# Where the transposes and router products of a token tile stand between output projection and routing

## The edit

Between the steps q = 1 and q = 2 of a tile's output projection TensorE now takes transposes: in tile 0 those of the first half of the last tile (its columns 0 to 511, complete once the first column half of the projection is added), in tiles 1 to 3 those of the tile before. The router's products of tile i - 1 follow right behind tile i. Behind the last tile there remain the router's products of tile 2, those of the last tile's first half, the transposes of its second half and their products. Since bank 4 and 5 are now used in another order, `tr_order` is new; the last tile's first half has buffers of its own (`hT3`), and the squares go to PSUM instead of the buffer that `hT3` took. On ScalarE the squares and the scaling of the tile before now stand ahead of a tile's evacuations, and the last tile's scaling and store (`h2_out(NT - 1)`) stand behind the copy of the logits.

```diff
--- before.py
+++ after.py
@@ -109,7 +109,7 @@
         sg = at("sg", [P, FF], f32, 40)
         hid = at("hid", [P, FF], f32, 41)
         hidT = at("hidT", [P, 2, P], f32, 42)
-        dump1 = at("dump1", [P, D], f32, Z + 20)
+        hT3 = [at(f"hT3_{h}", [P, 4, P], f32r, Z + 20 + 2 * h) for h in range(2)]
         y_g = at("y_g", [P, 2, NT, D], f32, Z + 36)
 
         raw_pre = [at(f"raw_pre{s}", [P, 1024], f32, raw0 + 4 * s) for s in range(SPLIT)]
@@ -125,7 +125,9 @@
 
             return PP * p + (2 * k if k < 4 else 8 + 2 * (k - 4)) + g
 
-        bank = [ctx.enter_context(nc.psum_tensor(f"bank{i}", [P, 512], f32)) for i in range(6)]
+        low, mid = [ctx.enter_context(nc.psum_tensor(n, [P, 1024], f32)) for n in ("low", "mid")]
+        bank = [v[:, c:c + 512] for v in (low, mid) for c in (0, 512)]
+        bank += [ctx.enter_context(nc.psum_tensor(f"bank{i}", [P, 512], f32)) for i in (4, 5)]
         wide = ctx.enter_context(nc.psum_tensor("wide", [P, 1024], f32))
         bank += [wide[:, 0:512], wide[:, 512:1024]]
 
@@ -198,7 +200,15 @@
 
         def tr_order(n, i, half):
 
+            if n == 2:
+                return 8 * n + ((7 * half) if i == NT - 1 else 1 + 2 * i + half)
             return 8 * n + (NT * half + i if n == 1 else 2 * i + half)
+
+        def tr_dst(n, i, half, low):
+
+            if n == 2 and i == NT - 1 and half == 0:
+                return hT3[low][:, :, :]
+            return (hT_lo if low else hT_hi)[:, 4 * half:4 * half + 4, i * P:(i + 1) * P]
 
         def tiles(cols):
 
@@ -339,7 +349,7 @@
                 if n == 24:
                     sp.wait_ge(pe_steps, STEPS * PRE)
                 if n == 32:
-                    sp.wait_ge(h_ok, 2 * NT)
+                    sp.wait_ge(h_ok, 2 * NT + 1)
                     sp.dma_start(gain[:, :], gains[2].partition_broadcast(P)).then_inc(gain_in, 16)
                     sp.wait_ge(lgT_ps, 1)
                 if n == 33:
@@ -485,13 +495,13 @@
 
             def squares(n, i):
                 ge(act, sumsq, 4 * n + i)
-                act.activation((dump, dump1, wide)[n][:, :], x[:, i, :], ACT.Square, accum_out=ss[:, 4 * n + i:4 * n + i + 1]).then_inc(sumsq, 1)
+                act.activation((dump, low if i else mid, wide)[n][:, :], x[:, i, :], ACT.Square, accum_out=ss[:, 4 * n + i:4 * n + i + 1]).then_inc(sumsq, 1)
 
             def tr_evac(n, i, half):
 
                 m = tr_order(n, i, half)
                 act.wait_ge(tr_ps, m + 1)
-                act.activation(hT_hi[:, 4 * half:4 * half + 4, i * P:(i + 1) * P],
+                act.activation(tr_dst(n, i, half, 0),
                                bank[4 + m % 2][:, :].rearrange("p (k q) -> p k q", k=4), ACT.Copy).then_inc(tr_hi, 1)
 
             for i in range(NT):
@@ -606,20 +616,20 @@
                 act.wait_ge(h2_ok, i + 1)
                 act.dma_start(h2_d[i * P:(i + 1) * P], h2[:, i, :]).then_inc(h2_st, 16)
 
-            act.wait_ge(x_add, 5)
-            squares(1, 0)
-            for i in range(NT):
-                if i + 1 < NT:
-                    act.wait_ge(x_add, 6 + i)
-                    squares(1, i + 1)
-                for half in range(2):
-                    tr_evac(2, i, half)
-                if i >= 1:
+            for i in range(NT):
+                act.wait_ge(x_add, NT + 1 + i)
+                squares(1, i)
+                if i == 0:
+                    tr_evac(2, NT - 1, 0)
+                else:
                     h2_out(i - 1)
-            h2_out(NT - 1)
-
+                if i < NT - 1:
+                    for half in range(2):
+                        tr_evac(2, i, half)
+            tr_evac(2, NT - 1, 1)
             act.wait_ge(lgT_ps, 1)
             act.activation(lgT, bank[7], ACT.Copy).then_inc(lgT_ok, 1)
+            h2_out(NT - 1)
             act.wait_ge(ex_in, 1)
             act.activation(rt[:, 160:176], rt[:, 144:160], ACT.Exp).then_inc(ex_ok, 1)
             act.wait_ge(ex_in, 2)
@@ -691,10 +701,9 @@
 
             def tr_lo_of(n, i, half):
                 m = tr_order(n, i, half)
-                dst = slice(4 * half, 4 * half + 4), slice(i * P, (i + 1) * P)
                 dve.wait_ge(tr_hi, m + 1)
-                dve.tensor_tensor(hT_lo[:, dst[0], dst[1]], bank[4 + m % 2][:, :].rearrange("p (k q) -> p k q", k=4),
-                                  hT_hi[:, dst[0], dst[1]].bitcast(f32), ALU.subtract).then_inc(tr_lo, 1)
+                dve.tensor_tensor(tr_dst(n, i, half, 1), bank[4 + m % 2][:, :].rearrange("p (k q) -> p k q", k=4),
+                                  tr_dst(n, i, half, 0).bitcast(f32), ALU.subtract).then_inc(tr_lo, 1)
 
             def norm(n, i, dst):
                 dve.scalar_tensor_tensor(out=dst, in0=x[:, i, :], scalar=rstd[:, 4 * n + i:4 * n + i + 1], in1=gain[:, :] if n else wide[:, :],
@@ -828,15 +837,17 @@
             dve.wait_ge(wr_hi_ok, 1)
             dve.tensor_tensor(wrs[:, :, 64:128], wr[:, :, :], wrs[:, :, 0:64].bitcast(f32), ALU.subtract).then_inc(wr_lo_ok, 1)
             dve.wait_ge(gain_in, 32)
+            dve.wait_ge(x_add, NT)
+            dve.tensor_tensor(h2[:, NT - 1, 0:512], x[:, NT - 1, 0:512], gain[:, 0:512], ALU.mult).then_inc(h_ok, 1)
             for i in range(NT):
                 add_out(1, i)
                 dve.wait_ge(x_add, NT + i + 1)
-                dve.tensor_tensor(h2[:, i, :], x[:, i, :], gain[:, :], ALU.mult).then_inc(h_ok, 1)
-                if i >= 1:
-                    for half in range(2):
-                        tr_lo_of(2, i - 1, half)
-            for half in range(2):
-                tr_lo_of(2, NT - 1, half)
+                c = slice(512 if i == NT - 1 else 0, D)
+                dve.tensor_tensor(h2[:, i, c], x[:, i, c], gain[:, c], ALU.mult).then_inc(h_ok, 1)
+                if i == 0:
+                    tr_lo_of(2, NT - 1, 0)
+                for half in range(2) if i < NT - 1 else (1,):
+                    tr_lo_of(2, i, half)
 
             def col(a, *dims):
                 n = int(np.prod(dims))
@@ -1215,34 +1226,39 @@
             pe.wait_ge(mul_ok, 12)
             block_T(P_OUT, P_OUT % SPLIT, hT, KT, bank, lambda i: None, between=later_halves)
 
-            def router(i):
-                pe.wait_ge(tr_lo, 18 + 2 * i)
-                for kt in range(KT):
-                    for h in (hT_hi, hT_lo):
-                        ins = mm(bank[7][:, i * P:(i + 1) * P], wrs[:, kt, :], h[:, kt, i * P:(i + 1) * P],
-                                 kt == 0 and h is hT_hi, kt == KT - 1 and h is hT_lo)
+            def router(i, halves=(0, 1)):
+                for half in halves:
+                    pe.wait_ge(tr_lo, tr_order(2, i, half) + 1)
+                    for k in range(4):
+                        for low in range(2):
+                            ins = mm(bank[7][:, i * P:(i + 1) * P], wrs[:, 4 * half + k, :], tr_dst(2, i, half, low)[:, k, :],
+                                     half + k + low == 0, half * k * low == 3)
                 return ins
 
-            def h2_T(i):
-                pe.wait_ge(h_ok, NT + i + 1)
-                transposes(2, lambda k: h2[:, i, k * P:(k + 1) * P], i)
+            def h2_T(i, halves=(0, 1)):
+                pe.wait_ge(h_ok, NT + 1 if i == NT - 1 and 0 in halves else NT + i + 2)
+                transposes(2, lambda k: h2[:, i, k * P:(k + 1) * P], i, halves)
 
             piece_ready(PRE - 2)
             for i in range(NT):
                 pe.wait_ge(x_add, i + 1)
+                if i == 2:
+                    pe.wait_ge(sumsq, NT + 1)
                 for q in range(4):
                     if i == 0 and q == 3:
                         piece_ready(PRE - 1)
                     step_T((P_OUT + 4 + q) % SPLIT, q, i, hT, KT, bank)
-                if i >= 1:
-                    h2_T(i - 1)
+                    if q == 1 and i == 0:
+                        h2_T(NT - 1, (0,))
+                    elif q == 1:
+                        h2_T(i - 1)
                 if i == 1:
                     pe.wait_ge(wr_lo_ok, 1)
-                if i >= 2:
-                    router(i - 2)
-            h2_T(NT - 1)
-            router(NT - 2)
-            router(NT - 1).then_inc(lgT_ps, 1)
+                if i >= 1:
+                    router(i - 1)
+            router(NT - 1, (0,))
+            h2_T(NT - 1, (1,))
+            router(NT - 1, (1,)).then_inc(lgT_ps, 1)
             pe.wait_ge(lgT_ok, 1)
             for i in range(NT):
                 ins = mm(bank[6][:, i * NR:(i + 1) * NR], lgT[:, i * P:(i + 1) * P], pair64[:, 0:NR], True, True)
```

## The program it belongs to

```python
merged = gates[:, :, 0, :] * ya + gates[:, :, 1, :] * yb
x = x + merged @ w_out[l]
h2 = rmsnorm(x, ffn_norm_g[l])
# hier_moe: top-1 group, then top-2 experts in it
g_prob = softmax(t @ w_rg + b_rg);  g_w, g_top = top_k(g_prob, 1)
e_logits = (t @ w_re + b_re).reshape(-1, N_GROUPS, EXPERTS_PER_GROUP)
top_v, top_i = top_k(e_logits of the group g_top, 2)
top_w = softmax(top_v) * g_w
hg = silu(einsum('nd,edf->nef', t, w_g)) * einsum('nd,edf->nef', t, w_u)
out = out + einsum('nef,efd->nd', hg * combine, w_d)
# after it
return rmsnorm(x + out, final_norm_g)
```

## Where the time went without the edit

| what | value |
|---|---|
| time, median of 3 (lowest to highest) | 666.01 us (665.39 to 668.94) |
| profiled execution, own time | 665.92 us |
| its span in the trace | 664.1 us |
| mean granted TensorE clock | 0.961 |
| busy: PE, DVE, ACT, POOL | 573.5, 227.8, 199.7, 52.5 us |

### Profiler output for the unedited kernel

The page is one execution under the profiler, slowest core; times in us unless marked ns, Lnnn a source line. Parts: engine busy times, 40 slices in busy tenths (PEclk is TensorE's granted clock), DMA queues, the critical chain, the costliest instruction groups (busy, mean ns, idle before and its releaser), DMA issues.

```text
span 664.1 us, 7954 instructions
## 1 busy us (share of the span) xinstructions
PE 573.5 (86%) x2912; PEld 365.8 (55%) x2912; DVE 227.8 (34%) x520; ACT 199.7 (30%) x392; POOL 52.5 (8%) x71
## 2 busy tenths in 40 slices
PE   5999999999899999998899957999999977777730
PEld 3778888777576688787788853433333322222200
DVE  4313222445765623363625454111111111111146
ACT  6314322546655626512222430211111111111102
POOL 3300000000000000000000011100010000000045
PEclk9999999999999999998999966999999999999985
DMA  7696233100300342223499396999999999999965
GB/s 280 190 418 227 90 114 101 65 1 0 128 1 1 113 162 106 79 96 126 150 406 363 128 393 215 411 410 409 412 409 410 410 411 410 411 410 411 394 210 221
DMA packets 47332, 161.12 MB, mean 243 GB/s; under 512 B 6545, under 2 KB 7729, under 8 KB 47298
## 3 DMA queue, kind: packets, MB, share of 16 engines
q1 hardware_dynamic: 39506, 137.07, 54.1%
q0 software_dynamic: 5168, 15.21, 6.3%
q10 hardware_dynamic: 2624, 8.39, 3.2%
HBM read 149.61 MB, written 15.24 MB: 248 GB/s over the span
## 4 chain that ended last, share of the span: by engine, by line
PE 72%; DMA 14%; DVE 6%; ACT 3%; issue 2%; POOL 1%; SPq 1%; ACTq 0%; POOLq 0%; DVEq 0%
PE bank L1031 55%; DMA raw<-moe_w 12%; PE wide L1031 11%; PE bank L1143 2%; PE bank L1046 2%; DVE w_lo L690 1%; DMA y_g<-y_d,ismall 1%; DVE hidT L985 1%; PE bank L1299 1%; SPq L351 1%; DVE hid L978 1%; DVE hid L980 1%; ACT sg L639 1%; DMA xg<-h_d,ismall 1%; ACT hT_hi L494 0%
## 5 line engine op out<-in xcount | busy, mean ns | idle before, releaser
L1031 PE MATMUL bank<-raw,xT 128*64 128x512 f32 x512 | 119.1, 606 | 20.5 <-DMA raw<-moe_w 19.3
L690 DVE TENSOR_TENSOR w_lo<-raw_pre,w_hi 128x1024 fp32r<-128x1024 f32 x48 | 58.3, 1224 | 147.8 <-ACT w_hi L484 147.7
L1031 PE MATMUL bank<-w_hi,hT_hi 128*128 128x512 f32 x224 | 90.4, 403 | 2.5 <-issue 1.3
L1031 PEld LDWEIGHTS bank<-raw,xT 128*64 128x64 f32 x512 | 35.6, 139 | 101.0 <-issue 64.2
L484 ACT ACTIVATE w_hi<-raw_pre 128x1024 fp32r<-128x1024 f32 x50 | 52.4, 1058 | 127.8 <-PE bank L1031 93.8
L1031 PE MATMUL bank<-w_lo,hT_hi 128*128 128x512 f32 x224 | 87.9, 392 | 0.0
L1031 PE MATMUL bank<-w_hi,hT_lo 128*128 128x512 f32 x224 | 87.6, 391 | 0.0
L1031 PE MATMUL wide<-raw,hidT 128*64 128x512 f32 x256 | 58.5, 599 | 8.3 <-DVE hidT L985 8.3
L978 DVE TENSOR_TENSOR hid<-bank,sg 128x256 f32<-128x256 f32 x16 | 6.8, 425 | 131.4 <-ACT sg L639 131.4
L1031 PEld LDWEIGHTS bank<-w_hi,hT_hi 128*128 128x128 f32 x224 | 42.3, 189 | 14.2 <-issue 5.7
L1031 PEld LDWEIGHTS bank<-w_hi,hT_lo 128*128 128x128 f32 x224 | 42.3, 189 | 9.2
(11 more groups left out here) (195 smaller groups left out, 710.6 us busy)
## 6 DMA issues: line engine op xcount, KB each, us to landing
raw<-moe_w SPq DMA_DIRECT2D x192, 512.0 KB, 15.6
raw_pre<-pre_w SPq DMA_DIRECT2D x50, 512.0 KB, 3.3
y_d<-y_sb ACTq DMA_DIRECT2D x32, 192.0 KB, 5.8
y_d<-zeros POOLq DMA_DIRECT2D x1, 4608.0 KB, 27.3
x<-x_in SPq DMA_DIRECT2D x4, 512.0 KB, 5.4
biasB<-diag_d SPq DMA_DIRECT2D x1, 2048.0 KB, 25.1
x<-x_in POOLq DMA_DIRECT2D x2, 1024.0 KB, 7.6
h_d<-h ACTq DMA_DIRECT2D x4, 512.0 KB, 8.1
```

The source lines that it names most:

```text
L690: dve.tensor_tensor(w_lo[s][:, :], raw_pre[s][:, :], w_hi[s][:, :].bitcast(f32), ALU.subtract).then_inc(lo_done, 1)
L1031: return pe.matmul(dst, lhsT, rhs, start=first, stop=last)
```

## Timing with the edit

The kernel now needs 0.77% more time.

The changed kernel took 671.75 us (median of 6, 669.31 to 673.23) against 666.56 us for the kernel before on the same chip: ratio 1.0077, 95% interval 1.0055 to 1.0100. It is slower, by 5.2 us. Timed once more beside the kernel before, it took 672.40 us, a ratio of 1.0110 (1.0085 to 1.0135).

The account below looks back on a forecast made before the run. TensorE's chain bounds the changed stage, transfers at about 410 GB/s bound the kernel from 415 us. Moved work 3.05, wait 2.6 and chain 5.6 for 8.4 give +2.9; 0.5 for the gather makes +3.4: 669.4 us, range 666.9 to 671.6.

Parts of the forecast that it names:

- The wait: Middle of tile 0: TensorE reaches the last tile's first transposes before VectorE's product is ready and stands about 2.6 us.
- The moved work: Ahead of the last tile's end: transposes (0.44 and 0.87 us) and one tile's router products (1.74) add 3.05 us.
- The chain behind the last tile: From the projection's end to the logits' copy: ScalarE sets the pace, 5.6 us instead of 8.4.
- TensorE's clock behind the gap: Tile 0 behind the wait: the forecast had no term for the clock, only the stop of about 2.6 us.
- The sum: At the logits' copy: 3.05 + 2.6 + 5.6 - 8.4 = +2.9 us.
- the gather: First gather: weight pieces that wait for the projection's end start 5.6 us later and reach into it, adding 0.5 us.
- Delay to the end, nearly one to one: From the logits' copy to the kernel's end: a shift of the copy should pass on nearly one to one.

## Review

### Why the prediction saw the wait and was too low in its sum

The forecast was 669.4 us, slower, between 666.9 and 671.6 us; the kernel took 671.75 us against 666.56, just above that range. Times that are given "late" below are read in the profiles against the kernel before, counted from the end of the output projection's first column half, where the stage of the change begins.

**The main cause.** The transposes of the last tile's first half stand in the middle of tile 0 of the output projection, but their input is a product that VectorE's in-order queue reaches only later. TensorE stood for 2.69 us, its granted clock then fell from 1.00 to the lower level, and the transposes and the second half of the tile took about 1.9 us more. With those transposes moved to the end of tile 0, and all else of the change kept, the kernel took 668.59 us, 1.0035 times the kernel before, where the changed kernel took 1.0077 and, timed again, 1.0110 times; on the same chip as the 668.59 us, the changed kernel with only the last tile's scaling put back took 673.04 us. With that wait alone put into the kernel before, it took 671.95 us, 1.0104 times; in its profile 1.7 us of that is a slow last product, which no run ties to the wait. Ahead of that product, when the last pair of experts begins its down product (the matmuls with `w_d`), the changed kernel was 6.0 and 6.6 us late in its two profiles, 2.7 us with the wait gone, and the kernel before with the wait alone 4.6 us. So the wait with the clock behind it makes 3.3 to 4.6 of 6.0 to 6.6 us; the rest is moved work and a longer gather, less the shorter chain.

**The wait: right.** The prediction read from VectorE's queue that TensorE would stand about 2.6 us; it was 2.69 us.

**The moved work: right.** It put 3.05 us of transposes and router products ahead of the projection's end. With the wait gone, the projection ended 3.39 us late.

**The chain behind the last tile: right.** For the way from the last tile's add to the copy of the router's logits it said 5.6 us in place of 8.4; the trace shows 5.84 in place of 8.38. So the change gains 2.5 us there and pays 3.4 for it: the overlap moved work in front of the critical point, on an engine that had next to no gap there to put it in.

**The step that failed: TensorE's clock behind the gap.** The sum took a stop of 2.6 us to cost 2.6 us and put the clock behind it at nothing. The stop cost 4.5 us at the end of the projection (7.9 us late with the wait kept, 3.4 with the wait gone). The 128x512 matmuls behind the gap started every 0.43 us and not every 0.23. When 12 matmuls whose results nobody reads filled the stop in the changed kernel, the clock stayed at 1.00 and the projection ended 1.56 us earlier; when they filled it in the kernel before, the projection ended 1.41 us earlier and the ratio fell from 1.0104 to 1.0040. The expected +2.9 us at the logits' copy was +5.39 us: 3.39 for moved work, 4.54 for wait and clock, less 2.54. Of the 2.5 us that the sum lacked there, the clock is 1.9. The products of the logits behind that copy also took 1.64 us and not 1.10, at a mean clock of 0.61; they took 1.42 with the wait gone, so only part of this can come from it.

**A term of the wrong size: the gather.** The prediction gave 0.5 us for weight pieces that reach into the first gather of tokens. The gather took 5.14 us against 3.42, 1.7 us more, and 0.8 us more in the second profile. The weights did move more beside it (0.82 MB against 0.52 in its first 3.4 us), but no run changed their stream alone, so that this is the reason is argued and not shown. The gather is also most of what is left when the wait is gone: the logits' copy is then only 0.85 us late, but the gather takes 4.86 us, the copy of the gathered tokens is 2.6 us late and so is the end of the span.

**Delay to the end, nearly one to one: roughly right.** At the logits' copy the changed kernel was 5.4 us late, at the copy of the gathered tokens 7.6 in one profile and 6.8 in the other, at the last down product 6.6 and 6.0, at the end of the span 5.9 and 6.0. What gave the difference back on the way was not isolated.

**The scaling and store of the last tile behind the logits' copy** had no measurable effect: with them put back ahead of it, the ratio was 1.0117 against 1.0110, although the store left 2.6 us earlier and the gather shrank to 3.56 us.

**What the clock's fall costs further on.** With the stop filled by idle matmuls, the last down product began 2.4 to 3.0 us earlier in the changed kernel and 2.5 us earlier in the kernel before with the wait. The times did not follow evenly: filled, the changed kernel stayed at a ratio of 1.0103, while the kernel before with the wait came from 1.0104 to 1.0040. In two profiles, the changed kernel with the stop filled and the kernel before with the unfilled stop, that last product ran at a mean clock of 0.68 and took 5.4 us and not 3.7. This hides 1.7 us of the filling's gain in the first and adds 1.7 us in the second.

**Open.** The profiles show one or two executions of each kernel. How often the clock falls behind the stop, and how often the last product runs slow, over the executions that make up the medians is not known.

### What to carry to other kernels

Before work is moved into a dense stretch of another engine, look up in that engine's queue when its input is really made: here one product stood behind three adds and a subtraction, and half a tile too early cost 4.5 us where the shorter tail gained 2.5. Price a stop of TensorE with the clock that may follow it, and look at what the profile shows behind similar gaps: the profile of the kernel before had one, 2.2 us long and followed by the lower level, 19 us ahead of this stage. When a stage's end also releases a stream of transfers, look at what a shorter chain behind it does to the next small, urgent transfer; in four of the five profiles with the shorter chain the gather took 4.2 to 5.1 us and not 3.4.

### What the runs showed of the hardware

A stop of 2.7 us of TensorE, after more than 12 us of unbroken work at a granted clock of 1.00, was followed by the lower level in all four profiles in which it was left unfilled: means of 0.54 in the changed kernel and 0.50 in the kernel before with the wait over 2.3 us behind it, and 0.52 in the changed kernel's second profile and 0.50 with the last tile's scaling put back. With 12 idle matmuls in the same place it stayed at 1.00 in both kernels. Each fall cost the projection 1.4 to 1.6 us beyond the stop itself (it ended 33.29 against 31.73, and 29.77 against 28.36 us after its first column half).

A shorter stop, 2.22 to 2.23 us in the same instructions of all eight profiles, was followed by the lower level in six of them (0.53 over 3.4 us in the kernel before) and not in two (1.00, both of the changed kernel, whose code up to there is that of its variants with a fall). The fall cost 1.4 to 1.5 us. So a stop of this length does not decide by itself whether the clock falls.

Not expected either was the last product at 5.4 us in place of 3.7 in two of eight profiles, with nothing changed near it.
